# Delta-rule inversion in a hybrid decoder layer: the 64-row level's two products on the later 64 columns and rows

## The diff under test

`later_heads` is a new helper beside `heads`. It uses only the last 64 columns of the stationary operand and so writes only the last 64 partitions of the PSUM bank; the moving operand is unchanged. Stages 1 and 2 of `apply` use it. ScalarE copies only the last 64 partitions into `prod_b`, whose first 64 are set to zero once by VectorE, and the subtraction works on the last 64 partitions of `vnew`.

```diff
+            def later_heads(out4, lhs, rhs):
+
+                later = slice(P // 2, P)
+                for h in range(GH):
+                    mm = nc.tensor.matmul(out4[later, h, :], lhs[:, h, later], rhs[:, h], start=True, stop=True)
+                return mm
+
...
-                    heads(bank4(B_R), ltm_last, vnew).then_inc(lxr_done, 1)
+                    later_heads(bank4(B_R), ltm_last, vnew).then_inc(lxr_done, 1)
                 elif s == 2:
                     pe.wait_ge(lxr_copied, u + 1)
-                    heads(bank4(B_R), xts, prod_b).then_inc(vnew_done, 1)
+                    later_heads(bank4(B_R), xts, prod_b).then_inc(vnew_done, 1)
...
-                    run(prod_b[:, :, :], bank4(B_R), ACT.Copy).then_inc(lxr_copied, 1)
+                    run(prod_b[P // 2:P, :, :], bank4(B_R)[P // 2:P], ACT.Copy).then_inc(lxr_copied, 1)
...
                         chain.then(nc.vector.memset(prod[:, :, :], 0.0))
+                        chain.then(nc.vector.memset(prod_b[:, :, :], 0.0))
                         nc.vector.memset(ltm_last[:, :, :], 0.0).then_inc(last_cleared, 1)
...
-                    tt(vnew[:, :, :], vnew[:, :, :], bank4(B_R), ALU.subtract).then_inc(vnew_ready, 1)
+                    tt(vnew[P // 2:P], vnew[P // 2:P], bank4(B_R)[P // 2:P], ALU.subtract).then_inc(vnew_ready, 1)
```

## What the kernel has to compute

```python
lower = where(strict, einsum('bhnid,bhnjd->bhnij', k_beta, k) * decay, 0.0)
t_inv = triangular_solve(eye + lower, eye, left_side=True, lower=True, unit_diagonal=True)
u = t_inv @ v_beta
w = t_inv @ (k_beta * exp(g)[..., None])
...
def step(state, inp):
    v_new = u_n - w_n @ state
    out = qd_n @ state + qk_n @ v_new
    state = state * exp(gl_n) + kd_n.T @ v_new
    return state, out
```

## The kernel as it stood

| | |
|---|---|
| time before, median of 3 runs | 1034.04 us (1032.93 to 1048.77) |
| profiled execution, its own time | 1031.5 us |
| span of its slowest core (core 3) | 1029.8 us |
| PE (matmul) busy | 872.7 us, 85% |
| PEld (weight load) busy | 471.6 us, 46% |
| DVE (VectorE) busy | 386.4 us, 38% |
| ACT (ScalarE) busy | 254.7 us, 25% |
| mean DMA rate | 262 GB/s |
| mean granted TensorE clock, core 3 | 0.990 |

### Profiler output for the unedited kernel

How to read it: one execution, slowest core, us unless ns; L and a number is a source line. 1 busy time by engine, 2 the same in 40 slices (tenths; PEclk the granted TensorE clock), 3 DMA queues, 4 the chain that set the end, 5 groups by cost and what they waited for, 6 DMA issues and landing times.

```text
span 1029.8 us, 13868 instructions; the slowest of 8 cores (1023.3 to 1029.8 us)
## 1 busy us (share of the span) xinstructions
PE 872.7 (85%) x5738; PEld 471.6 (46%) x5738; DVE 386.4 (38%) x719; ACT 254.7 (25%) x380; POOL 16.3 (2%) x47
## 2 busy tenths in 40 slices
PE   5999999999999999999999998667666666666675
PEld 4677867765675666666744433212211111111122
DVE  5788675655664676766573201000000000000001
ACT  5655223421322434434333202111111100000000
POOL 2000000000000000000000000000000000000000
PEclk9999999999999999999999999999999999999999
DMA  8773477766678766757999999999999999999995
GB/s 250 226 206 120 113 195 212 174 210 159 177 204 215 205 167 194 209 154 214 281 340 342 330 305 343 345 325 344 348 337 328 345 343 334 339 345 341 332 335 199
DMA packets 65389, 269.99 MB, mean 262 GB/s; under 512 B 8480, under 2 KB 22816, under 8 KB 43568
## 3 DMA queue, kind: packets, MB, share of 16 engines
q1 hardware_dynamic: 64016, 264.90, 82.6%
q0 software_dynamic: 1312, 4.23, 1.0%
HBM read 264.35 MB, written 4.75 MB: 261 GB/s over the span
## 4 chain that ended last, share of the span: by engine, by line
PE 44%; DMA 42%; DVE 11%; issue 2%; ACT 1%; SPq 0%; DVEq 0%; ACTq 0%
DMA w_more<-w_stream_in 20%; PE ps L822 19%; DMA w_raw<-w_stream_in 14%; PE ps L851 12%; PE ps L858 5%; DMA w_late<-w_stream_in 4%; PE ps L863 4%; DMA w_early<-w_stream_in 3%; DVE y_t L1320 2%; DVE w_lo L1311 1%; PE ps L1008 1%; DVE act L1668 1%; DVE rstd L1681 1%; PE ps L1012 1%; PE ps L995 1%
## 5 line engine op out<-in xcount | busy, mean ns | idle before, releaser
L822 PE MATMUL ps<-act,w_hi 128*128 128x512 f32 x768 | 255.9, 415 | 14.9 <-DVE act L1668 10.5
L822 PEld LDWEIGHTS ps<-act,w_hi 128*128 128x128 f32 x768 | 140.1, 191 | 57.1 <-issue 23.1
L1647 DVE TENSOR_TENSOR x<-x,ps 128x256 f32<-128x256 f32 x8 | 3.4, 422 | 413.7 <-PE ps L858 413.7
L822 PE MATMUL ps<-act,w_lo 128*128 128x512 f32 x384 | 152.9, 398 | 0.0
L851 PE MATMUL ps<-w_raw,own_f 128*64 128x512 f32 x416 | 99.8, 600 | 0.0
L851 PE MATMUL ps<-w_more,u_f 128*64 128x512 f32 x256 | 64.8, 622 | 34.5 <-DMA w_more<-w_stream_in 34.5
L822 PEld LDWEIGHTS ps<-act,w_lo 128*128 128x128 f32 x384 | 73.1, 190 | 17.1
L851 PE MATMUL ps<-w_more,gate 128*64 128x512 f32 x224 | 56.7, 619 | 26.6 <-DMA w_more<-w_stream_in 26.6
L851 PE MATMUL ps<-w_raw,gate 128*64 128x512 f32 x192 | 47.7, 605 | 23.8 <-DMA w_raw<-w_stream_in 23.8
L1226 ACT ACTIVATE own_sum<-ps 128x512 f32<-128x512 f32 x16 | 9.5, 597 | 228.0 <-PE ps L851 228.0
L1311 DVE TENSOR_TENSOR w_lo<-w_raw,w_hi 128x1024 fp32r<-128x1024 f32 x41 | 50.1, 1222 | 36.8 <-ACT w_hi L1061 36.5
(11 more groups left out here) (275 smaller groups left out, 994.4 us busy)
## 6 DMA issues: line engine op xcount, KB each, us to landing
w_more<-w_stream_in SPq DMA_DIRECT2D x80, 1024.0 KB, 9.3
w_raw<-w_stream_in SPq DMA_DIRECT2D x125, 512.0 KB, 7.4
w_raw<-w_stream_in SPq DMA_DIRECT2D x57, 1024.0 KB, 9.2
w_late<-w_stream_in SPq DMA_DIRECT2D x20, 1024.0 KB, 9.3
w_early<-w_stream_in SPq DMA_DIRECT2D x20, 512.0 KB, 6.7
w_early<-w_stream_in SPq DMA_DIRECT2D x10, 1024.0 KB, 8.9
kv_scratch<-s_t POOLq DMA_DIRECT2D x16, 256.0 KB, 6.4
x_raw<-x_t_in SPq DMA_DIRECT2D x3, 1024.0 KB, 16.4
```

The source lines that it names most:

```text
L822: mm = nc.tensor.matmul(ps[:, bank, :], wt[:, SPLIT_INDEX[n] % SPLIT, w], a[:, k, :], start=first and kk == 0 and i == 0, stop=last and kk ...
```

## Forecast, written ahead of the run

TensorE's in-order stream was taken to bound the kernel to about 500 us, the weight stream the rest. Sixteen products would save 3.8 us, the dozen ahead 2.9, two thirds counted as 2: 1032 us against 1034.04, range 1027.5 to 1037.

## Timing with the edit

The edit hardly moved the run time (+0.16%).

| | before | changed |
|---|---|---|
| median of 22 runs | 1033.86 us | 1035.02 us |
| ratio to before, 95% interval | | 1.0016 (1.0009 to 1.0024) |
| span of the slowest core, profiled | 1029.8 us (core 3) | 1032.1 us (core 1) |
| PE (matmul) busy on that core | 872.7 us | 871.6 us |

The kernel became 0.16% slower, 1.7 us by the ratio (0.9 to 2.5 us), where I had forecast 2 us less. It lies inside both the range given and the class of no change by over 2%, but on the other side of the time before. The ratio and its interval compare only executions in which no die ran at a lower granted clock; the medians are of all 22. The two busy times in the table are of different cores, and busy time differs by about 6 us between the cores of one execution; as the mean of the eight cores PE was busy for 870.4 us before and 871.7 us after.

A forecast was written before the change was run, and what follows sets the result against it.

The forecast's parts named there:

- the class of no change by over 2%: Whole kernel: a time within 2% of before, given a chance of 0.98; faster or slower by over 2%, 0.01 each.
- The saving for each product: Delta-rule products on TensorE: an instruction falls from 0.137 to about 0.11 us, a product saves about 0.24 us.
- The comparison of a 16-column instruction with a 128-column one: TensorE, 512 streamed columns: two 16-column instructions began 0.4 us apart, two 128-column ones took 1.05 us; ratio prices narrower weights.
- Half of the work as a saving: Products on TensorE: 64 stationary columns, same count, one array half, no running side by side; only the narrower stationary's cost remains.
- The strongest way to end slower: Inside products: unhidden loads or drains make instructions 0.22 us, a product 0.7 us dearer, time 1042 us; slower by over 2%: 0.01.
- The neighbours: TensorE around the products: no step given; one product's eight instructions, 1.09 us together, priced all sixteen.
- Where time counts: TensorE bounds until about 500 us, then the weight stream; a dozen products ahead save 2.9 us, two thirds taken.
- ScalarE and VectorE: Copy and subtraction keep 512 elements for each partition, durations unchanged; VectorE's new memset costs under a microsecond, once.

## Review

### Why the prediction was wrong

The main cause of the slower time: TensorE pays for each change between instructions with 128 columns of weights and instructions with 64, about 0.17 us on average, and the change put two such changes around each of ten products that stand between 128-column projections (+0.32 to +0.35 us each), while it took two away around five products that stand between 64-column ones (-0.25 to -0.37 us each). At the sixteenth, between one of each, nothing was gained or lost (-0.03 us). The sum is about +1.7 us of TensorE's stream, nearly all of it ahead of 500 us; measured were +1.7 us (0.9 to 2.5). Read in one piece, from a matmul ahead of the first product to one at 505 us, the stream took 317.2 us before and 318.8 us after, at a granted clock of 1.00 in both. With the narrowed products kept only between 128-column instructions the kernel took 2.4 us more than before (1.3 to 3.3), although it had fewer of them; with only the copy, the subtraction and the memset changed, no product's surroundings moved by more than 0.011 us.

**The saving for each product: wrong.** The prediction took an instruction from 0.137 us to 0.11 us for its narrower weights, and expected 0.24 us for each of sixteen products. Two things failed in that step.

- The 0.137 us was a group's span of 1.09 us divided by eight, read at a product between 64-column instructions. That span also held 0.19 us of the two changes of form at its ends. In the middle of a product the instructions start 0.112 us apart with 128 columns of weights, and 0.109 us apart with 64. Eight of them save 0.02 us, not 0.24.
- The comparison of a 16-column instruction with a 128-column one (0.4 us apart against 1.05 us for two) set one interval between starts against a group's length, which also holds its changes at the edges. The same quantity has to be read on both sides: the starts of the two 16-column instructions are 0.44 us apart, and those of two 128-column ones with the same 512 streamed columns 0.43 us. The pair that was quoted is 0.53 us apart because it stands right behind a 64-column group. Like for like there was no saving for fewer columns.

**Half of the work as a saving: worth nothing.** The prediction rightly said that all eight instructions now use the same half of the array and can't run side by side, but didn't draw the consequence: the other half stands idle for that time. With all the work put back as two 64-column products for each head, one in each half, sixteen instructions took the same 1.09 us as the eight, and the surroundings of all sixteen products together became 1.64 us longer, against 1.72 us with half of the work.

**The strongest way to end slower: the direction right, the mechanism and size wrong.** The prediction named loads and drains that no longer hide, but inside the product, at every instruction (+0.7 us for each product, 1042 us). They stay hidden inside and show only where the form changes. The weight load's row shows it: ahead of the narrowed product it has a gap of 0.36 us, and ahead of the next projection's load one of 0.17 us, where before the change both loads ran under the matmul ahead of them without a gap. Whether the price is that of the late load or of the array running empty isn't separated by these runs.

The Trainium skill, in "TensorEngine Tiling (Array Packing)", section "Key Properties", states that changing the tiling mode, and not only the tile, drains the TensorE. This case's trace agrees, with the gaps of 0.36 and 0.17 us on the weight loads. In a kernel whose heads alternate between 64 and 128 columns, the starts around a change moved from 0.11 us to between 0.16 and 0.21 us apart, and every two changes more than before cost 0.33 to 0.35 us.

**The neighbours: a step that was missing.** The row from which the product was priced stood between two groups of 64-column instructions, and the sum used it for all sixteen. Ten of the products stand between 128-column instructions. Further down the same timeline, the second product, at 198.64 us, was followed by the next projection 0.81 us later, against 1.09 us for the first one at 192.09 us. Two places with the same eight instructions and different lengths were the sign.

**Where time counts: not contradicted, but hardly tested.** The prediction said that only TensorE time ahead of about 500 us reaches the end, since the weight stream is saturated from there on, and let two thirds of it arrive. For the change, 1.66 us ahead of 500 us stand beside 1.7 us measured (0.9 to 2.5); for narrowing only between 128-column instructions, 2.65 us beside 2.4 us (1.3 to 3.3). The intervals hardly tell these sums from the ones over all products, 1.72 and 3.33 us, and don't tell them from two thirds of themselves. A kernel whose form alternates within each product separates them better: it added 7.1 us ahead of 500 us and 9.1 us in all, and 4.2 us (2.6 to 5.8) arrived. Neither sum arrives as a whole, and two thirds of 7.1 us lie inside the interval. Which wait gives the rest back is open.

**ScalarE and VectorE: right.** The copy went from 0.597 to 0.593 us and the subtraction from 0.664 to 0.692 us on half as many partitions, and the memset took 0.485 us once. With these alone changed, and all the products left as before, the surroundings of all products together moved by 0.01 us.

### What to carry to other kernels

In products like these, of 32-bit floats with 128 streamed columns, halving the columns of the stationary operand saved nothing on TensorE by itself (0.109 us from start to start instead of 0.112); it can pay only if the other half gets work at the same time. Before changing a small product's form, look at what stands on both sides of it in the stream: keep it in the form of its neighbours, and give small products of one form places next to each other. Price an instruction by the distance between starts inside a group, and the group's edges apart from it; a span divided by a count mixes the two.

### What the runs showed of the hardware

- Two 64-column products in the two halves of the array, over 128 streamed columns, cost no more than one: their instructions start 0.006 us apart, and a pair's slot is 0.109 us, as that of one alone.
- The opposite case appeared too: between 64-column instructions the 128-column product was the dear one, and a change that only altered its form, with all the work kept, made each such place 0.25 to 0.37 us cheaper.
- The cost of a change of form counts as PE busy time: in the stretch from 188 to 505 us the changed kernel is 1.6 us longer, and PE is busy for about 314.8 us instead of 313.3. It is seen as such only on the distances between starts and on the weight loads' rows.
